# Differential attention on one core: the scaling of the second map goes from VectorE to ScalarE

### Which function is being tuned?

```python
def diff_attention(h, k, v, w_q, lam_q1, lam_k1, lam_q2, lam_k2, subln_g, w_o, lambda_init):
    ...
    for i in range(S // Q_BLOCK):
        end = (i + 1) * Q_BLOCK
        q_blk = q[:, i * Q_BLOCK:end]
        k_pre = k[:, :end]
        v_pre = v[:, :end]
        s = jnp.einsum("bqhcd,bkhcd->bhcqk", q_blk, k_pre,
                       preferred_element_type=jnp.float32) * scale
        ...
        p = jax.nn.softmax(s + bias[None, :, None], axis=-1)
        attn = p[:, :, 0] - lam * p[:, :, 1]
        outs.append(jnp.einsum("bhqk,bkhe->bqhe", attn.astype(v.dtype), v_pre))
    o = jnp.concatenate(outs, axis=1)
    o = rmsnorm(o, subln_g) * (1.0 - lambda_init)
    return o.reshape(B, S, V_WIDTH) @ w_o
```

### What does the change do?

VectorE's multiplication of the second map by `rlam` (one value for each partition: the reciprocal row sum times minus lambda) becomes an activation of ScalarE, `Copy` with the scale `rlam`, in place in the same buffer. ScalarE issues it as the first instruction of its row, waiting for `rlam`; VectorE's sum of the two maps waits for it through a new semaphore.

```diff
+        p1_ok = sem("p1_ok")
...
+            def second_scaled(t):
+
+                w = (t % TB + 1) * P
+                act.wait_ge(att_s, 2 * t + 2)
+                act.activation(sc1[:, 0:w], sc1[:, 0:w], ACT.Copy, scale=rlam).then_inc(p1_ok, 1)
+
...
             def row(h, i):
                 t, last = TB * h + i, h == HEADS - 1
+                second_scaled(t)
                 if i == 5:
                     out_root(h, 0)
                 weights_split(h, i, 0)
...
                 dve.reciprocal(rrow, rowsum[:, m:m + 2]).then_inc(att_s, 1)
-                dve.wait_ge(att_s, 3 * t + 1)
+                dve.wait_ge(att_s, 2 * t + 1)
                 dve.tensor_tensor(rlam, rrow[:, 1:2], neg_lam, ALU.mult).then_inc(att_s, 1)
-                dve.wait_ge(att_s, 3 * t + 2)
-                dve.tensor_scalar(sc1[:, 0:w], sc1[:, 0:w], rlam, None, ALU.mult).then_inc(att_s, 1)
-                dve.wait_ge(att_s, 3 * t + 3)
+                dve.wait_ge(p1_ok, t + 1)
                 dve.scalar_tensor_tensor(p0, p0, rrow[:, 0:1], sc1[:, 0:w], ALU.mult, ALU.add).then_inc(a_ok, 1)
```

### What did one profiled run look like?

How to read it: one execution, slowest core, us unless ns; L and a number is a source line. 1 busy time by engine, 2 the same in 40 slices (tenths; PEclk the granted TensorE clock), 3 DMA queues, 4 the chain that set the end, 5 groups by cost and what they waited for, 6 DMA issues and landing times.

```text
span 2558.1 us, 26686 instructions
## 1 busy us (share of the span) xinstructions
PE 2384.9 (93%) x10767; PEld 1917.1 (75%) x10767; DVE 1509.8 (59%) x2246; ACT 783.9 (31%) x1204; POOL 61.3 (2%) x51
## 2 busy tenths in 40 slices
PE   7995799999999999999989888689999999999997
PEld 5883578888778888877667667577788888888885
DVE  6998599896556444457777776665533333332333
ACT  5211432222434222234444444432321121111113
POOL 0000000000000000021110010000000000000000
PEclk9997899999999999999999999899999999999998
DMA  3110223333323333310111010201111111111111
GB/s 125 45 42 25 66 83 97 93 91 98 87 88 91 99 95 101 94 57 30 34 33 34 25 30 17 95 22 49 42 44 56 50 44 48 56 42 52 50 33 66
DMA packets 279192, 155.12 MB, mean 61 GB/s; under 512 B 5701, under 2 KB 273310, under 8 KB 279070
## 3 DMA queue, kind: packets, MB, share of 16 engines
q1 hardware_dynamic: 279070, 153.42, 20.2%
HBM read 145.54 MB, written 7.86 MB: 60 GB/s over the span
## 4 chain that ended last, share of the span: by engine, by line
PE 78%; DVE 16%; ACT 3%; issue 2%; DMA 1%; SPq 0%; ACTq 0%; DVEq 0%
PE ps L1415 25%; PE ps L1417 25%; PE ps L1416 25%; DVE cacc L1010 2%; DVE cvA L1010 2%; PE ps L1398 2%; DVE rb L1258 1%; DVE sc L1237 1%; PE ps L1472 1%; DVE Wl L1183 1%; ACT sc L799 1%; DVE sc L1235 1%; DVE Sl L1151 1%; DVE Wl L930 1%; ACT ATh L812 1%
## 5 line engine op out<-in xcount | busy, mean ns | idle before, releaser
L1415 PE MATMUL ps<-Sh,Wl 128*128 128x512 f32 x2304 | 936.8, 407 | 26.0 <-DVE Sl L1042 9.9
L1416 PE MATMUL ps<-Sl,Wh 128*128 128x512 f32 x2304 | 907.3, 394 | 0.0
L1417 PE MATMUL ps<-Sh,Wh 128*128 128x512 f32 x2304 | 906.7, 394 | 0.0
L1415 PEld LDWEIGHTS ps<-Sh,Wl 128*128 128x128 f32 x2304 | 439.0, 191 | 139.0 <-issue 38.2
L1417 PEld LDWEIGHTS ps<-Sh,Wh 128*128 128x128 f32 x2304 | 438.5, 190 | 94.3
L1416 PEld LDWEIGHTS ps<-Sl,Wh 128*128 128x128 f32 x2304 | 439.3, 191 | 90.3 <-issue 6.3
L930 DVE TENSOR_TENSOR Wl<-raw,Wh 128x1024 fp32r<-128x1024 f32 (+3 forms) x246 | 286.0, 1163 | 126.0 <-ACT Wh L621 124.4
L621 ACT ACTIVATE Wh<-raw 128x1024 fp32r<-128x1024 f32 (+3 forms) x246 | 245.7, 1002 | 321.8 <-PE ps L1417 170.2
L1126 DVE TENSOR_TENSOR xT<-ps,xT 128x512 f32<-128x512 f32 x112 | 77.4, 691 | 241.9 <-PE ps L1417 241.9
L1119 DVE TENSOR_TENSOR tmp<-ps,rstd 128x512 f32<-128x512 f32 x66 | 45.6, 691 | 162.9 <-PE ps L1417 162.9
L1110 DVE TENSOR_TENSOR tmp<-ps,rstd 128x512 f32<-128x512 f32 x66 | 45.5, 690 | 159.1 <-PE ps L1417 159.1
(11 more groups left out here) (167 smaller groups left out, 2648.3 us busy)
## 6 DMA issues: line engine op xcount, KB each, us to landing
raw<-in_ffn_w_dram SPq DMA_DIRECT2D x148, 512.0 KB, 3.8
raw<-in_pw_w_dram SPq DMA_DIRECT2D x32, 512.0 KB, 3.8
raw<-in_ffn_w_dram SPq DMA_DIRECT2D x32, 448.0 KB, 3.7
raw<-in_ffn_w_dram SPq DMA_DIRECT2D x24, 384.0 KB, 3.4
xrow<-in_x_dram SPq DMA_DIRECT2D x8, 512.0 KB, 7.5
raw<-in_w_q_dram SPq DMA_DIRECT2D x8, 512.0 KB, 4.0
raw<-in_w_k_dram SPq DMA_DIRECT2D x8, 512.0 KB, 3.9
raw<-in_w_v_dram SPq DMA_DIRECT2D x8, 512.0 KB, 3.8
```

Source lines behind the costliest of these rows:

```text
L1415: pe.matmul(dst, ll, rh, start=start, stop=False)
L1416: pe.matmul(dst, lh, rl, start=False, stop=False)
L1417: return pe.matmul(dst, lh, rh, start=False, stop=stop)
```

### How long did it take before?

| | |
|---|---|
| median of 3 runs (lowest to highest) | 2559.77 us (2559.55 to 2560.63) |
| the profiled execution | 2559.71 us, span 2558.1 us, mean granted clock 0.973 |
| busy over the span | TensorE 2384.9 us (93%), VectorE 1509.8 (59%), ScalarE 783.9 (31%) |
| busy from 1355 to 1425 us, one head (70 us) | TensorE 62.50 us, VectorE 50.26, ScalarE 31.36, granted clock 0.98 |
| the scaling of the second map, x64 (L1235, VectorE) | 0.285 to 0.754 us each by width |

### What did the forecast say?

Where a row waits, VectorE's series bounds attention, TensorE being short of filling. Five rows' scaling, 4.01 against 2.75 us (1.26 more), plus 0.35 for handoffs: 1.6 us a head, times 8, 13 us: 2573 us, between 2565 and 2585.

### Did it help?

Change in run time: +0.43%.

The kernel after takes 2572.39 us, median of 5 runs (2569.79 to 2572.99), against 2560.63 us (2559.55 to 2561.58) of the kernel before, measured beside it: 11.8 us more by the medians. The ratio of the runs is 1.0043 with a 95% interval of 1.0029 to 1.0058, that is 11.0 us more, between 7.4 and 14.9: slower, clear of the noise.

The account below looks back on a forecast made before the run.

Parts of the forecast that it names:

- Where the chain passes: Attention, one followed head: scaling is on the chain in rows of 256, 384, 512, 896, 1024 columns; TensorE hides the other three.
- The other way out: Attention: TensorE's filling and ScalarE's earlier release of other work absorb the longer series; time stays 2560 us; same given 0.05.
- ScalarE free by then: Start of ScalarE's scaling in each row: ScalarE has finished the row before, so the move adds no queueing.
- ScalarE's price: Scaling in the five chain rows: 4.01 us on ScalarE against 2.75 on VectorE, 1.26 us a head more.
- the crossings: Handoffs VectorE to ScalarE (0.11 us against 0.04 inside VectorE) and back (0.04): 0.07 us more a row, 0.35 a head.
- VectorE's pieces in the chain: VectorE's scaling in the five chain rows before the change: 0.36 + 0.43 + 0.50 + 0.70 + 0.76 = 2.75 us a head.
- Eight equal heads: Whole attention: the 1.6 us more of the one followed head, times 8, is 13 us.
- TensorE's clock: After the 1024-column row: longer pauses of TensorE could bring another stretch at half clock, costing more; no size given.

### Why was the prediction right?

Predicted were 2573 us, between 2565 and 2585: 1.6 us more in each of eight heads. Measured were 2572.39.

**The main cause.** The scaling did not leave the series reciprocal, product with lambda, scaling, sum, transposes; it only went to an engine that takes longer for it, and VectorE, which runs in order, waited. In the five rows of a head whose series TensorE has to wait for (256, 384, 512, 896 and 1024 columns), ScalarE took 4.04 us (0.508 + 0.614 + 0.724 + 1.044 + 1.147) where VectorE had taken 2.70 (0.352 + 0.419 + 0.487 + 0.687 + 0.753): 1.34 us a head. Eight such heads are 10.7 us, and the rows that the chain really passes through 9.3, of 11.8 measured by the medians and 11.0 by the ratio (7.4 to 14.9). With ScalarE doing these five rows alone the kernel was 9.5 us slower; doing the other three rows alone it was not slower at all (ratio 1.0000, 0.9991 to 1.0009); and with ScalarE's piece cut to 128 columns, about 0.40 us in every row, it was 5.6 us faster than before (3.1 to 7.7), where 2.70 - 2.02 = 0.68 us in eight heads is 5.5, and 4.7 by the rows of the chain.

**Where the chain passes: right for the head that was followed.** The prediction took these five rows from the chain of one head and held the other three to be hidden. The other way out, that TensorE's filling takes up the longer series in all rows and the time stays, did not come: the kernel took 11.8 us more, and TensorE's wait for the sum grew from 60.4 to 67.9 us. Why a longer piece in a hidden row costs nothing can be seen in the row of 768 columns: after its sum and the evictions VectorE waits for a square root of ScalarE anyway, which waits for TensorE. The reciprocal that takes this root, in VectorE's timeline, first of the kernel before, then of the kernel after (in brackets its idle time):

```profile
1394.72 1.75 DVE L1258 RECIPROCAL rb<-rb 128x256 f32<-128x256 f32 x1 [0.65 <-ACT rb L826]
```

```profile
1399.76 1.75 DVE L1264 RECIPROCAL rb<-rb 128x256 f32<-128x256 f32 x1 [0.34 <-ACT rb L833]
```

The wait fell from 0.65 to 0.34 us; the row's sum had come 0.27 us later against that of the row ahead, and that was given back here. The prediction also held ScalarE free by then: right, it waited for `rlam` in all 64 rows, 94.5 us in all.

**ScalarE's price: right to 0.03 us a head.** The prediction laid a line through a scaled copy of 1024 columns and an exponential of 256 and got 4.01 us for the five rows; they took 4.04. ScalarE's piece grows by 0.83 ns a column, (1147 - 403) / 896, VectorE's by 0.52 ns, so the wide rows lose most. The Trainium skill, on the page "ScalarE: Activation LUTs", section "What ACT_TABLE_LOAD costs", gives 186 ns + 0.833 ns a column, and about 93 ns for each operand with one value per partition, which makes an estimate of 1132 ns for this copy of 1024 columns; the trace agrees within 15 ns. The Trainium skill's page "VectorE: DVE Perf Modes", section "The perf-mode tier table", gives VectorE's `tensor_scalar` in float32 a double rate and `tensor_tensor` a single one; the trace has 0.52 ns a column for the scaling and 1.04 for the sum of the maps, (1284 - 351) / 896, which agrees, though this sum is a `scalar_tensor_tensor`, which that table does not list.

**Two small terms were off.** The prediction charged 0.07 us a row, 2.8 us in all, for the crossings, from one gap of 0.11 us between an eviction and an exponential. The traces show 0.07 us for both crossings, against 0.08 us for the two gaps that they replace. The gap of that size in the head that was followed, from 1404.78 to 1404.89, was no crossing: ScalarE was still at a copy (L812, to 1404.99) when the eviction ended. ScalarE's timeline in the kernel before:

```profile
1404.39 0.60 ACT L812 ACTIVATE ATh<-ps 128x512 fp32r<-128x512 f32 x1 [4.52 <-PE ps L1398]
1404.89 1.14 ACT L799 ACTIVATE sc<-sc,small 128x1024 f32<-128x1024 f32 x1
```

Where ScalarE had waited for an eviction (L1222), the exponential (L799) began 0.04 us after its end at 1351.08; VectorE's line, then ScalarE's:

```profile
1351.00 0.08 DVE L1222 DVE_READ_ACCUMULATOR2_ANT small<- 128x1 f32 x1
```

```profile
1351.12 0.40 ACT L799 ACTIVATE sc<-sc,small 128x128 f32<-128x128 f32 x1 [1.73 <-DVE small L1222]
```

On the other side, VectorE's pieces in the chain were counted with their gaps, 2.75 us instead of 2.70, which took 0.4 us from the sum. With these and the 0.03 us a head of the point above the sum would have been 10.7 us, and the time 2571 us, inside the range of 2565 to 2585 as well.

**Eight equal heads: too simple, and the agreement is in part luck.** The prediction multiplied one head by eight, which is 40 rows. Followed through the whole attention, the chain of the kernel before passes through the scaling in 35 rows, and that of the kernel after through the same 35: all five in five heads, but only those of 256, 896 and 1024 columns in the first, of 256, 384 and 1024 in the seventh and of 256, 384, 512 and 1024 in the last. The seventh head, from the chain of the kernel before (start us, us, what):

```profile
1572.49 0.36 DVE sc L1235
...
1579.55 0.43 DVE sc L1235
...
1616.34 0.76 DVE sc L1235
```

At their lengths these 35 rows cost 8 x 0.156 + 7 x 0.195 + 6 x 0.237 + 6 x 0.357 + 8 x 0.394 = 9.3 us. In the two profiles the last sum of the attention ends 12.0 us later after the change; of this, 9.2 us came in the rows, 1.2 us was there at the first sum, and 1.6 us came at the passages from head to head. So the five rows too many, and the price of the crossings that was not there, were made up by terms that stood outside the sum. The first of all sums was already 1.2 us later after the change, and the delay was there before the first scaling; the product for `rlam` of the first row, first in the kernel before, then after:

```profile
1147.12 0.16 DVE L1233 TENSOR_TENSOR small<-small 128x1 f32<-128x1 f32 x1
```

```profile
1148.24 0.16 DVE L1241 TENSOR_TENSOR small<-small 128x1 f32<-128x1 f32 x1
```

This 1.1 us lies ahead of the first instruction that the change moves, and it does not go with the move: with ScalarE doing only the five rows, the first sum came 0.05 us later than in the kernel before, with the three hidden rows 1.00 us later, and with the short piece 0.62 us earlier. At the passages it is TensorE's clock, which the prediction had named as a risk. After the 1024-column row TensorE has waited for the sum, and in all passages but one of the kernel before the projections that follow run for a stretch at the lower of the clock's two levels, 1.2 instead of 2.4 GHz: in the timeline a product starts every 0.43 us there, and every 0.23 us later. The stretch from this row's sum to the next head's first one, before and then after, for two heads (length, busy times, granted clock, DMA):

```profile
1341.10:1353.10 12.00, 11.09 (x46) 8.76 (x47) 5.77 (x16) 4.15 (x10) 0.00 (x0) 0.75 0.01 1
...
1618.40:1627.70 9.30, 8.37 (x46) 6.71 (x47) 5.79 (x17) 4.16 (x10) 0.00 (x0) 1.00 0.00 0
```

```profile
1347.10:1358.00 10.90, 10.04 (x47) 7.88 (x48) 5.43 (x15) 4.55 (x11) 0.00 (x0) 0.84 0.01 2
...
1627.40:1638.40 11.00, 10.07 (x47) 7.96 (x48) 5.50 (x16) 4.55 (x11) 0.00 (x0) 0.84 0.00 0
```

By the ends of the sums, in one head the kernel after got 1.0 us back, in the other it lost 1.7, at nearly the same work. Summed over the seven passages the kernel after stood 2.4 us worse in these two profiles, that with five rows on ScalarE 1.5, that with three hidden rows 1.0, that with the short piece 0.5. Where ScalarE scales the row of 128 columns, which ends a passage, 7 x 0.116 = 0.8 us of this is that row's own longer piece, and the row of 256 columns gives it back (with the three hidden rows, 0.8 us in eight heads); that leaves 1.6, 1.5, 0.1 and -0.3 us. The granted clock went with it: in the first, third and last passage it was 0.84, 0.75 and 1.00 before and 0.85, 0.76 and 1.00 with the three hidden rows, but 0.75, 0.84 and 0.84 both after the change and with the five rows, and 0.84 in all three with the short piece. So the pattern returns in two kernels whose chain is equally long, but it does not simply grow with the wait: the last passage lost as much with the short piece (1.7 us). There is one profile of each kernel, and why the clock stays low longer in one passage than in another stays open.

### What carries over to other kernels?

Work moved to an idle engine gains time only if the engine that gives it away has something else to do meanwhile, or if the other engine is quicker at it; where its next instruction needs the result, the series stays and only its length counts, so compare the two engines' times for that very shape. Then count only the places where the chain really passes: here the same move was free in three rows of a head (ratio 1.0000 with those alone) and cost 9.5 us in the other five, and one head did not stand for all eight. A drop in busy time on the unloaded engine (36 us here) says nothing about the end.

### What did the runs show of the hardware?

I had expected a handoff between VectorE and ScalarE to cost more than one between two dependent instructions of VectorE. It did not: 0.07 us for two crossings against 0.08 us for two waits on itself.

And VectorE's product for `rlam`, one column, takes 0.16 us, but in 13 of the 64 rows 0.46 to 1.02 us in the kernel before and 0.33 to 0.82 us in the kernel after. In all 13, in both kernels, it ends within 0.02 us of the end of a multiplication of GpSimd, and in none of the other 51 was GpSimd at work when it began. Two of the 13 in the timeline of the kernel before, VectorE's and then GpSimd's instruction:

```profile
1382.94 0.74 DVE L1233 TENSOR_TENSOR small<-small 128x1 f32<-128x1 f32 x1
...
1408.92 0.46 DVE L1233 TENSOR_TENSOR small<-small 128x1 f32<-128x1 f32 x1
```

```profile
1381.76 1.90 POOL L547 TENSOR_TENSOR raw<-raw,vec 128x1024 f32<-128x1024 f32 x1 [5.10 <-DMA raw<-in_w_k_dram]
...
1407.47 1.90 POOL L547 TENSOR_TENSOR raw<-raw,vec 128x1024 f32<-128x1024 f32 x1
```

The ends are at 1383.68 and 1383.66, and at 1409.38 and 1409.37. No run here took GpSimd's work away, so that it holds VectorE up is read from these ends and not tried.
